# Attention probabilities of seven steps: from TensorE transposes to VectorE block transposes and transfers through DRAM

## The edit

Steps 4 to 10 (46 blocks of 128x128 in all) no longer go through TensorE's transposes and ScalarE's moves. VectorE transposes each 32x32 block inside the probabilities of a head. The sync queue writes both heads' blocks to DRAM in one transfer, waits until it is written, and reads it back in four transfers of 32 rows of DRAM each, which put the blocks where the transpose needs them. TensorE weighs the values of these steps four steps after their scores, not three. ScalarE does all scalings of these steps. The load of the last unit of w_o moves behind the transfers of step 9 in the sync queue. The rest of the diff declares memory and semaphores, and counts them anew.

```diff
--- before.py
+++ after.py
@@ -91,6 +91,7 @@
 ATT_TILES = ((0, 1), (2,), (3,))
 PER_PAIR = len(ATT_TILES)
 ATT_STEPS = PER_PAIR * ATT_H // 2
+TURNED = range(4, 11)
 HALF = S // 2
 PROB_BUFS = 3
 MOVES = 16
@@ -198,7 +203,8 @@
         rden = sb("rden", [P, 4 * ATT_H], F32, mix)
         late = ExitStack()
         probs = [[sb(f"probs{j}_{e}", [P, S], F32, late) for e in range(2)] for j in range(PROB_BUFS)]
-        probsT = [[sb(f"probsT{j}_{e}", [P, S], F32, late) for e in range(2)] for j in range(2)]
+        turned = [sb(f"probsT{j}", [P, 2 * S], F32, late) for j in range(2)]
+        probsT = [[both[:, e * S:(e + 1) * S] for e in range(2)] for both in turned]
         o_hi = sb("o_hi", [P, 2, S], F32R, late)
         o_lo = sb("o_lo", [P, 2, S], F32R, late)
         late.close()
@@ -213,6 +219,8 @@
         late.close()
         mix.close()
         sq_att = [projT[:, T_GQ + p, :] for p in range(4)]
+        turn_blocks.append(projT[:, T_AQ:T_AQ + 2, :].rearrange("p n f -> p (n f)"))
+        turn_dram = [nc.dram_tensor(f"turn_dram{j}", (P, 2 * S), F32, kind="Internal").ap() for j in range(2)]
         out_part = [projT[:, T_AQ + j, :] for j in range(2)]
         o_gla = [gt[1][0], gt[1][1], gt[2][0], gt[2][1]]
         sq_gla = [projT[:, T_GK, :], projT[:, T_GK + 1, :], gt[0][0][:], gt[0][1][:]]
@@ -430,12 +441,22 @@
 
         def on_scalar(s, e):
 
+            if s in TURNED:
+                return True
             return s % 2 == 1 if s < SHARED_FROM else e == 1
 
         def scaled_count(s, e):
 
             mine = on_scalar(s, e)
             return sum(on_scalar(r, f) == mine for r in range(s + 1) for f in range(2) if (r, f) <= (s, e))
+
+        def pe_turns(s):
+
+            return 2 * sum(r not in TURNED for r in range(s))
+
+        def blocks_of(s):
+
+            return strip_width(s) // P
 
         def unit_size(u):
             if u >= U_LAST:
@@ -492,8 +513,25 @@
             sp.dma_start(raw_ga[:].rearrange("p k c -> p (k c)"), w_ga).then_inc(ga_in, 16)
             phase(U_MIX, 4, lambda n: w_proj[n])
             phase(U_MIX + 4, 4, lambda n: w_v[n])
-            phase(U_MIX + 8, 4, lambda n: w_proj[n + 4])
-            phase(U_MIX + 12, 4, lambda n: w_o[n])
+            for n in range(4):
+                load(U_MIX + 8 + n, 0, w_proj[n + 4])
+            for n in range(3):
+                load(U_MIX + 12 + n, 0, w_o[n])
+            for s in TURNED:
+                n = s - TURNED[0]
+                width = 2 * blocks_of(s) * 32
+                sp.wait_ge(turn_ready, 2 * n + 2)
+                if n >= 2:
+                    sp.wait_ge(turn_landed[n % 2], 64 * (n // 2))
+                sp.dma_start(turn_dram[n % 2][:, 0:4 * width], turn_blocks[n % 2][:, 0:4 * width]).then_inc(turn_written, 16)
+                sp.wait_ge(turn_written, 16 * (n + 1))
+                sp.wait_ge(pv_done, s - 1)
+                for a in range(4):
+                    sp.dma_start(turned[s % 2][:, a * width:(a + 1) * width],
+                                 turn_dram[n % 2][32 * a:32 * a + 32, 0:4 * width].rearrange("r (b f) -> b r f", b=4)
+                                 ).then_inc(turn_landed[n % 2], 16)
+                if s == 9:
+                    load(U_MIX + 15, 0, w_o[3])
             ffn(U_FFN2, up2, down2)
             for n in range(2 * ST - 2):
                 t, half = n // 2, n % 2
@@ -860,8 +898,7 @@
             def move_probsT(s):
                 width = strip_width(s)
                 for e in range(2):
-                    q = 2 * s + e
-                    act.wait_ge(pt_done, q + 1)
+                    act.wait_ge(pt_done, pe_turns(s) + e + 1)
                     if s >= 2:
                         act.wait_ge(pv_done, s - 1)
                     nc.scalar.activation(probsT[s % 2][e][:, 0:width], ps[2 + e][:, 0:width], ACT.Copy).then_inc(pt_out, 1)
@@ -884,12 +921,11 @@
                     move_tile(tile // 2, tile % 2)
                 if k == 8:
                     scale_scalar(k - 1)
-                    move_probsT(k - 2)
                 if k < ATT_STEPS:
                     exp_scores(k)
                 if 1 <= k <= ATT_STEPS and k != 8 and on_scalar(k - 1, 1):
                     scale_scalar(k - 1)
-                if k >= 2 and k != 8:
+                if k >= 2 and k - 2 not in TURNED:
                     move_probsT(k - 2)
                 if k in (1, 4):
                     n = (1, 4).index(k) + 1
@@ -1274,7 +1310,11 @@
                 for e in range(2):
                     dve.wait_ge(s_done, 2 * s + e + 1)
                     if s >= PROB_BUFS:
-                        dve.wait_ge(pt_done, 2 * (s - PROB_BUFS) + e + 1)
+                        old = s - PROB_BUFS
+                        if old in TURNED:
+                            dve.wait_ge(turn_ready, 2 * (old - TURNED[0]) + e + 1)
+                        else:
+                            dve.wait_ge(pt_done, pe_turns(old) + e + 1)
                     for i, cols in strips(s):
                         q = stat(s, i, e)
 
@@ -1309,6 +1349,18 @@
                             strip = probs[s % PROB_BUFS][e][:, cols]
                             ins = nc.vector.tensor_scalar(strip, strip, rden[:, q:q + 1], None, ALU.mult)
                         ins.then_inc(dve_scaled, 1)
+
+            def turn_probs(s):
+
+                n, width = s - TURNED[0], strip_width(s)
+                for e in range(2):
+                    dve.wait_ge(act_scaled, scaled_count(s, e))
+                    if n >= 2:
+                        dve.wait_ge(turn_written, 16 * (n - 1))
+                    at = turn_blocks[n % 2][:, 0:2 * width].rearrange("p (b n f) -> p n b f", b=4, f=32)
+                    nc.vector.transpose(at[:, e * blocks_of(s):(e + 1) * blocks_of(s), :, :],
+                                        probs[s % PROB_BUFS][e][:, 0:width].rearrange("p (n b f) -> p n b f", b=4, f=32)
+                                        ).then_inc(turn_ready, 1)
 
             def low_heads(p):
                 dve.wait_ge(att_round, p + 1)
@@ -1510,6 +1562,8 @@
                     scale_probs(k - 1)
                 if k < ATT_STEPS:
                     mask_scores(k)
+                if k - 2 in TURNED:
+                    turn_probs(k - 2)
                 if k in (6, 8):
                     rotated(k - 1 if k == 8 else 6)
                 if k and k != 8:
@@ -1959,13 +2012,26 @@
                         pe.wait_ge(att_squared, p - 1)
                     else:
                         pe.wait_ge(gla_half, 4)
-                pe.wait_ge(pt_out, 2 * s + 2)
+                if s in TURNED:
+                    n = s - TURNED[0]
+                    pe.wait_ge(turn_landed[n % 2], 64 * (n // 2 + 1))
+                else:
+                    pe.wait_ge(pt_out, pe_turns(s) + 2)
+
+                def turned_block(e, at):
+
+                    if s not in TURNED:
+                        return probsT[s % 2][e][:, at:at + P]
+                    count = blocks_of(s)
+                    whole = turned[s % 2][:, 0:2 * count * P].rearrange("p (a n f) -> p a n f", a=4, f=32)
+                    return whole[:, :, e * count + at // P, :]
+
                 for i, cols in strips(s):
                     for j in range(i + 1):
                         for e in range(2):
                             h, at = 2 * p + e, cols.start + j * P
                             last = nc.tensor.matmul(ps[6 + p % 2][HD * e:HD * (e + 1), i * P:(i + 1) * P],
-                                                    att_values(j, h), probsT[s % 2][e][:, at:at + P],
+                                                    att_values(j, h), turned_block(e, at),
                                                     start=j == 0, stop=j == i, skip_group_check=True)
                 last.then_inc(pv_done, 1)
 
@@ -2015,10 +2081,14 @@
                 for h in range(len(PART_STEPS)):
                     if PART_STEPS[h] == k:
                         gla_part(h // 2, h % 2)
-                if 2 <= k < ATT_STEPS + 2:
+                if 2 <= k < ATT_STEPS + 2 and k - 2 not in TURNED:
                     transpose_probs(k - 2)
-                if k >= 3:
+                if k >= 3 and k - 3 not in TURNED:
+                    if k - 4 in TURNED:
+                        weigh_values(k - 4)
                     weigh_values(k - 3)
+                elif k >= 4 and k - 4 in TURNED:
+                    weigh_values(k - 4)
             pe.wait_ge(att_squared, 3)
             pe.wait_ge(att_ready, 3)
             heads_part(0, (0, 1, 2))
```

More of the change, by code:

```diff
@@ L145, in layer_program @@
         cat_low.close()
+        turn_low = ExitStack()
+        sb("under_turn", [P, 17 + GLA_W * ST // S, S], F32, turn_low)
+        turn_blocks = [sb("turn_blocks0", [P, 2 * S], F32, turn_low)]
+        turn_low.close()
         hidden_mem[2] = ffn_hidden(2)
@@ L285, in layer_program @@
         rden_done = sem("rden_done")
+        turn_ready = sem("turn_ready")
```

(7 more changed lines are left out.)

## The computation

```python
x = x + 0.5 * swiglu(rms_norm(x, ffn1_norm[l]), ffn1_w1[l], ffn1_w3[l], ffn1_w2[l])
h = rms_norm(x, mix_norm[l])
proj = h @ w_in[l]
...
o_att = dilated_attention(q, k, v)          # p = exp(s - m); o = p @ v / den, per pattern
...
o_att = rms_norm(o_att, att_out_norm[l])
x = x + jnp.concatenate([o_gla, o_att], axis=-1) @ w_out[l]
x = x + 0.5 * swiglu(rms_norm(x, ffn2_norm[l]), ffn2_w1[l], ffn2_w3[l], ffn2_w2[l])
```

## Baseline

| what | value |
|---|---|
| time, median of 3 runs | 934.14 us |
| time of the profiled execution | 934.35 us |
| span of its profile | 932.6 us |
| TensorE (PE) busy | 923.7 us, 99% |
| VectorE (DVE) busy | 676.9 us, 73% |
| ScalarE (ACT) busy | 448.0 us, 48% |
| granted TensorE clock, mean | 0.999 |
| TensorE's share of the chain that ended last | 96% |

### One profiled run, no edit

How to read it: one execution, slowest core, us unless ns; L and a number is a source line. 1 busy time by engine, 2 the same in 40 slices (tenths; PEclk the granted TensorE clock), 3 DMA queues, 4 the chain that set the end, 5 groups by cost and what they waited for, 6 DMA issues and landing times.

```text
span 932.6 us, 14814 instructions
## 1 busy us (share of the span) xinstructions
PE 923.7 (99%) x5902; PEld 808.3 (87%) x5902; DVE 676.9 (73%) x981; ACT 448.0 (48%) x690; POOL 49.0 (5%) x35
## 2 busy tenths in 40 slices
PE   9999999999999999999999999999999999999997
PEld 6889998899999886888778778889998889999885
DVE  6887975369998567554387758787994358999626
ACT  7545641135655345531446964554563125565323
POOL 0000029200000000000022000000000000000000
PEclk9999999999999999999999999999999999999999
DMA  7222233322322242233212013222223322232562
GB/s 293 91 91 91 91 103 104 115 86 97 131 91 85 93 178 91 91 103 106 86 46 91 7 56 120 91 91 86 96 80 136 102 90 91 97 131 91 166 128 91
DMA packets 37710, 95.66 MB, mean 103 GB/s; under 512 B 22928, under 2 KB 24336, under 8 KB 29456
## 3 DMA queue, kind: packets, MB, share of 16 engines
q1 hardware_dynamic: 16224, 91.89, 28.1%
q10 hardware_dynamic: 21424, 2.91, 2.0%
HBM read 90.07 MB, written 2.10 MB: 99 GB/s over the span
## 4 chain that ended last, share of the span: by engine, by line
PE 96%; DVE 1%; issue 1%; ACT 1%; DMA 1%; SPq 0%; DVEq 0%; ACTq 0%
PE bank L1588 18%; PE bank L1589 18%; PE bank L1590 18%; PE bank L1644 12%; PE bank L1648 12%; PE bank L1646 12%; PE bank L1934 1%; PE bank L1967 1%; PE bank L1950 1%; DMA x<-in_xw 1%; PE bank L1697 0%; PE bank L1699 0%; PE bank L1689 0%; PE bank L1605 0%; DVE x_tok L1394 0%
## 5 line engine op out<-in xcount | busy, mean ns | idle before, releaser
L554 ACT ACTIVATE w_hi<-raw 128x2048 fp32r<-128x2048 f32 (+2 forms) x54 | 91.3, 1690 | 156.5 <-PE bank L1590 144.1
L963 DVE TENSOR_TENSOR w_lo<-raw,w_hi 128x2048 fp32r<-128x2048 f32 (+2 forms) x54 | 109.9, 2035 | 54.3 <-ACT w_hi L554 53.8
L1644 PE MATMUL bank<-tok_sums,w_hi 128*128 128x256 f32 x528 | 148.9, 282 | 0.0
L1648 PE MATMUL bank<-tok_sums,w_lo 128*128 128x256 f32 x528 | 148.7, 282 | 0.0
L1646 PE MATMUL bank<-tok_sums,w_hi 128*128 128x256 f32 x528 | 148.6, 281 | 0.0
L1588 PE MATMUL bank<-h_both,w_hi 128*128 128x512 f32 x296 | 117.8, 398 | 0.1
L1589 PE MATMUL bank<-h_both,w_hi 128*128 128x512 f32 x296 | 115.3, 390 | 0.0
L1590 PE MATMUL bank<-h_both,w_lo 128*128 128x512 f32 x296 | 115.3, 390 | 0.0
L1648 PE MATMUL bank<-h_both,w_lo 128*128 128x256 f32 x396 | 111.7, 282 | 0.0
L1644 PE MATMUL bank<-h_both,w_hi 128*128 128x256 f32 x396 | 111.6, 282 | 0.0
L1646 PE MATMUL bank<-h_both,w_hi 128*128 128x256 f32 x396 | 111.5, 282 | 0.0
(11 more groups left out here) (247 smaller groups left out, 1711.3 us busy)
## 6 DMA issues: line engine op xcount, KB each, us to landing
raw<-in_up SPq DMA_DIRECT2D x43, 1024.0 KB, 4.8
raw<-in_w_proj SPq DMA_DIRECT2D x8, 1024.0 KB, 4.8
raw<-in_down1a SPq DMA_DIRECT2D x8, 768.0 KB, 4.1
raw<-in_down2a SPq DMA_DIRECT2D x8, 768.0 KB, 4.1
raw<-in_down1b SPq DMA_DIRECT2D x8, 640.0 KB, 3.9
raw<-in_down2b SPq DMA_DIRECT2D x5, 1024.0 KB, 4.8
raw<-in_w_v SPq DMA_DIRECT2D x4, 1024.0 KB, 4.8
raw<-in_w_o SPq DMA_DIRECT2D x4, 1024.0 KB, 4.8
```

Of the source, the lines that this page charges most:

```text
L554: nc.scalar.activation(w_hi[slot_of(u)][:, 0:size], raw[u % 2][:, 0:size], ACT.Copy).then_inc(w_round, 1)
L963: nc.vector.tensor_tensor(w_lo[slot_of(u)][:, 0:size], raw[u % 2][:, 0:size], w_hi[slot_of(u)][:, 0:size].bitcast(F32), ALU.subtract).then ...
L1644: nc.tensor.matmul(out, hi[:, cols], both[:, 0, :], start=start and p == 0, stop=False, skip_group_check=True)
L1648: last = nc.tensor.matmul(out, lo[:, cols], both[:, 0, :], start=False, stop=p == PAIRS - 1, skip_group_check=True)
```

## On the chip

Run time went up by 4.1%.

The changed kernel takes 972.51 us, the median of 5 runs (971.55 to 973.80), against 934.02 us before: a ratio of 1.0411, 95% interval 1.0399 to 1.0422. It is slower by 38.5 us.

The account below looks back on a forecast made before the run. TensorE was taken to bound the kernel, 99% of the span; about 6 us of transposes leave it, mostly lost to VectorE, then DRAM trips end the attention 2 to 5 us later: 936.8 us, range 931.5 to 942.

Parts of the forecast that it names:

- the price of a trip: Write of a step's blocks to DRAM and its four reads back: estimated at 5.5 to 7 us per step.
- the backlog: Sync queue: steps come every 3 to 4.5 us, so DRAM trips queue; steps 10 and 11 end 2 to 5 us later.
- The load of w_o ahead of step 10: Sync queue: step 10's write stands behind the last 1 MB of w_o, 4.8 us, and lands near 545 to 548.
- VectorE's pace: Attention: 14 block transposes, 8 us in all, delay VectorE and hold TensorE; most of the gain is gone by step 10.
- the 6 us of transposes: TensorE in the attention: 46 transposes of seven steps leave it, about 6 us gained if nothing else takes over.

## Looking back

### Why the prediction was wrong

**The direction was right, the size was not.** The forecast was 936.8 us in a range of 931.5 to 942; measured were 972.5, slower by 38.5 us where slower by 2.7 was forecast.

**Main cause: the four reads of a step run on 4 of the 16 DMA engines.** The changed kernel's reads put a dimension of 4 outermost on the DRAM side ("b r f", b of 4). While only they drain, the mean share of the 16 DMA engines is 0.23 to 0.25, a quarter. The reads of a step take 7.7 to 8.4 us from the first issue to landing (6.9 in the last step, with no write behind them), and the next step's write stands behind them in the same queue, so that a step takes 9.2 us where it takes 3.6 with the trips left out (519.60 to 541.25 us over six steps). With the reads cut along the other axis, 32 entries outermost, and the same 512 pieces, bytes, queue and waits, they took 3.7 to 4.3 us, once 5.4, a step 5.2, and the kernel 948.3 us: 24.2 us of the loss from this one edit. The share of the engines rose to 0.69 while only these reads drained, with about the same engine time in all (1.27 and 1.37 us of all 16, an estimate from the shares). The trace gives the mean of the 16 engines and not each of them, and no run tried an outermost size between 4 and 32. The Trainium skill, DMA: Bandwidth & Descriptors, section "Why a DMA increments its semaphore by 16 and not by 1", states that a DMA uses the largest number of engines up to 16 that divides the slowest dimension of both sides; the DMA share of a quarter and the run with 32 outermost agree.

**The step that failed: the price of a trip, 5.5 to 7 us.** The prediction let each step pay that for its write and its four reads. It took the price from transfers with 128 and 32 entries outermost, a store of 256 KB at 2.0 us and a move of 128 KB at 3.4. Bytes were compared, and the shape of the access was not. The first trip took 10.0 us (515.31 to 525.33) with an empty queue, of which the write took 2.3, as such rows promise, and the reads 7.7. With the reads cut along the other axis it took 6.1 (514.66 to 520.75), inside the predicted 5.5 to 7: the price held for that shape, and not for the one in the kernel. A third more bytes added little to the narrow reads: 384 KB took 7.7 to 8.2 us and 512 KB 8.3 and 8.4, in 512 pieces either way.

**A second step failed: the backlog.** The prediction saw that trips of 5.5 to 7 us meet steps of 3 to 4.5 us, and that they queue, but charged only the last step with it. Each step of a chain that is slower than its consumer adds its difference: 9.2 less 3.6 us, six times after the first step, is an estimate of 34 us, and TensorE waited 32.9 us for reads. Even with the reads cut along the other axis, and a trip at its predicted price, the period was 5.2 us, and the kernel took 948.3, still out of the range.

**The load of w_o ahead of step 10 was right, and its effect undersized.** The prediction let step 10 stand behind the last 1 MB of the output projection's weights (w_o) in the sync queue, at 4.8 us. With the reads cut along the other axis, moving that load behind the last trip took another 6.6 us off, to 941.7: the write itself became 3.7 us faster, less than the 4.8, and the rest lay in what followed, since TensorE had stood idle for 6.0 us and then run at the lower clock, 0.50 (28 matmuls in 3.26 us, against 1.75). The prediction had no term for the clock.

**VectorE's pace took much of the gain, but not where it was foreseen.** The prediction said that most of the 6 us of transposes would be lost to VectorE's turns even with no trip, its last scaling moving from 535.70 to about 538 us, and step 11's transposes waiting for it. With the trips left out the kernel took 932.3 us, 1.9 less than before, though TensorE's busy time fell by 5.4. But the last scaling started at 535.19, and nothing waited for it: TensorE waited 3.2 us for VectorE earlier, for a rotary sum (1.92), a mask (0.41) and a weight's low part (0.84). The turns cost 0.5 us for 384 columns and 0.65 for 512.

**The sum.** From 932.3 us without trips to 972.5: with the edits in this order, 24.2 us for the narrow reads, 6.6 for the load ahead of the last step, and 9.4 that stay when both are mended (941.7), where TensorE still waits 8.4 us in four places for reads and is busy for 4.1 us longer than without trips (922.4 against 918.3), at a lower mean clock (0.993 against 0.999). What holds these 9.4, the write that the sync queue waits out or the latency of a trip against one step of delay, stays open: writes from ScalarE's queue together with the reads cut along the other axis gave 942.2 us, but there the last write waited 3.8 us for one of two buffers in DRAM, and the last reads stood behind the load of w_o, so that it does not tell them apart.

### What to carry to other kernels

Price a transfer by its access pattern, not by its bytes: look for a row of the profile with the same outermost dimension, and where it is small, put the rows or partitions outermost instead. When a chain in one queue is slower per step than the engine it feeds, multiply the difference by the number of steps: in this kernel the one step of delay that was given did not hide a lower rate. Ask what else stands in that queue, a weight load ahead of the last link above all.

### What was not expected of the hardware

- Reads of 384 and 512 KB in four transfers took nearly the same time at a quarter of the engines' share, 7.7 to 8.2 and 8.3 to 8.4 us, with 512 pieces in both. That the count of pieces sets the time is not shown: no run varies it alone.
- Another queue did not free a write from the reads: issued from ScalarE's queue it took 5.4 us for 384 KB in the median of three and 3.8 in that of two others, against 2.3 with nothing beside it.
- Idle time of TensorE cost more than itself. In the changed kernel the granted clock was 0.50 (1.2 of 2.4 GHz) from 525 to 540 us, behind a stretch of 5 us with 0.14 us of work, and 16 matmuls took 1.97 us where they take 1.09 at 1.00. TensorE was busy for 930.0 us, against 918.3 with the same instructions and no trips. Most of these 11.7 us lay beside the transfers, where the chain that ended last has no TensorE; what showed was the last weighing, 28 matmuls in 3.16 us, against 1.75 without trips.
